# Two more seven-product pairs in each of two FFNs, in runs of two, with the modulation pieces dealt out anew

## The edit

In the second and third FFN eleven pairs instead of nine are made with seven products: pairs 4, 6, 7, 9, 10, 12, 13, 15, 16, 18 and 20. Pairs 7, 10, 13 and 15 use the second set of sum tiles and banks. The modulation pieces of these two FFNs are put into other pairs; of the third FFN's, three move from gate/up pairs into down blocks 2, 5 and 8. The first FFN and all functions stay as they are.

```diff
--- before.py
+++ after.py
@@ -81,15 +81,15 @@
 LATE_UNIT = 15
 X_ONLY = 28
 SEVENS = ((7, 9, 11, 14, 17, 19),
-          (4, 6, 8, 10, 12, 14, 16, 18, 20),
-          (4, 6, 8, 10, 12, 14, 16, 18, 20))
+          (4, 6, 7, 9, 10, 12, 13, 15, 16, 18, 20),
+          (4, 6, 7, 9, 10, 12, 13, 15, 16, 18, 20))
 MODS_GU = ({2: 1, 3: 1, 4: 2, 5: 2, 6: 2, 8: 2, 9: 1, 10: 2, 11: 1, 12: 2, 13: 2, 14: 1, 15: 2, 16: 2, 18: 2, 19: 2, 20: 2},
-           {1: 1, 5: 1, 7: 2, 9: 2, 10: 1, 11: 1, 12: 1, 13: 1, 14: 1, 15: 2, 17: 2, 19: 2, 20: 1},
-           {1: 1, 5: 1, 6: 1, 7: 2, 9: 2, 11: 2, 12: 1, 13: 2, 14: 2, 15: 2, 16: 2, 17: 2, 18: 2, 19: 2, 20: 2})
+           {1: 1, 2: 1, 3: 1, 5: 2, 8: 2, 11: 2, 14: 2, 16: 1, 17: 2, 18: 1, 19: 2, 20: 1},
+           {1: 1, 2: 1, 3: 1, 5: 2, 8: 2, 11: 2, 14: 2, 16: 1, 17: 3, 18: 2, 19: 3, 20: 3})
 MODS_DN = ({0: 1, 1: 1, 2: 1, 3: 1, 4: 1, 5: 1, 6: 1, 7: 1, 8: 1, 9: 1, 10: 1, 11: 1, 12: 2, 13: 1, 14: 1, 15: 1, 16: 1, 17: 1},
            {0: 1, 1: 1, 2: 1, 3: 1, 4: 1, 5: 1, 6: 1, 7: 1, 8: 1, 9: 1, 10: 1, 11: 1, 12: 1, 13: 1, 14: 1, 15: 1, 16: 1, 17: 1},
-           {0: 1, 1: 1, 2: 1, 3: 1, 4: 1, 5: 1, 6: 1, 7: 1, 8: 1, 9: 1, 10: 1, 11: 1, 12: 1, 13: 1, 14: 1, 15: 1, 16: 1, 17: 1})
-SECOND = ((), (), ())
+           {0: 1, 1: 1, 2: 2, 3: 1, 4: 1, 5: 2, 6: 1, 7: 1, 8: 2, 9: 1, 10: 1, 11: 1, 12: 1, 13: 1, 14: 1, 15: 1, 16: 1, 17: 1})
+SECOND = ((), (7, 10, 13, 15), (7, 10, 13, 15))
 HALVES_AT = ({20: (0, 1), 21: (2, 3, 4)},
              {21: (0, 1, 2, 3, 4)},
              {21: (0, 1, 2, 3, 4)})
```

## What the kernel has to compute

```python
D_MODEL, SEQ, CTX_LEN, D_FF, DEPTH, N_MOD = 1024, 256, 256, 2816, 2, 9

def _swiglu(x, w_gu, w_down):
    g, u = jnp.split(x @ w_gu, 2, axis=-1)
    return (jax.nn.silu(g) * u) @ w_down

for l in range(DEPTH):
    mod = (silu_c @ w_mod[l] + b_mod[l]).reshape(B, N_MOD, D_MODEL)
    mod_c = (silu_cc @ w_mod[l] + b_mod[l]).reshape(1, N_MOD, D_MODEL)
    h = h + 0.5 * m[2][:, None] * _swiglu(_modulate(_rms(h, norm_w[l, 0]), m[0], m[1]),
                                          ffn1_w_gu[l], ffn1_w_down[l])
    ...
```

## Where the time went without the edit

| what | us |
|---|---|
| median of 3 runs | 1620.0 (1619.54 to 1620.85) |
| profiled execution, its own time | 1619.6 |
| its span | 1617.9 |
| TensorE (PE) busy | 1607.8 (99%) |
| TensorE weight load (PEld) busy | 1407.4 (87%) |
| VectorE (DVE) busy | 1257.3 (78%) |
| ScalarE (ACT) busy | 697.3 (43%) |
| mean DMA rate | 155 GB/s |

### Profiler output for the unedited kernel

The page is one execution under the profiler, slowest core; times in us unless marked ns, Lnnn a source line. Parts: engine busy times, 40 slices in busy tenths (PEclk is TensorE's granted clock), DMA queues, the critical chain, the costliest instruction groups (busy, mean ns, idle before and its releaser), DMA issues.

```text
span 1617.9 us, 24542 instructions
## 1 busy us (share of the span) xinstructions
PE 1607.8 (99%) x9540; PEld 1407.4 (87%) x9540; DVE 1257.3 (78%) x1926; ACT 697.3 (43%) x1068; POOL 84.6 (5%) x149
## 2 busy tenths in 40 slices
PE   8999999999999999999999999999999999999999
PEld 4889898889878898999988898999988997999888
DVE  5889887888878678788878788888766587887654
ACT  5433233324856454333333154333333275665542
POOL 0000000100000100000000000001000000100000
PEclk9999999999999999999999999999999999999999
DMA  9455554663321223344445434445645332355554
GB/s 378 152 195 176 175 178 149 194 196 105 109 75 53 79 92 118 132 168 156 170 142 189 165 111 133 144 155 200 208 159 205 125 111 82 113 197 182 184 190 148
DMA packets 69615, 250.48 MB, mean 155 GB/s; under 512 B 7552, under 2 KB 8576, under 8 KB 69376
## 3 DMA queue, kind: packets, MB, share of 16 engines
q1 hardware_dynamic: 51072, 181.84, 33.5%
q0 software_dynamic: 18432, 67.12, 11.9%
HBM read 247.88 MB, written 1.05 MB: 154 GB/s over the span
## 4 chain that ended last, share of the span: by engine, by line
PE 95%; DVE 2%; DMA 1%; ACT 1%; issue 0%; DVEq 0%; ACTq 0%
PE ps L1741 28%; PE ps L1742 28%; PE ps L1743 28%; PE ps L1784 3%; PE ps L1832 2%; PE ps L1785 2%; PE ps L1834 1%; PE ps L2153 1%; PE ps L1893 1%; PE ps L2121 1%; DMA raw<-wstream 1%; PE ps L2135 0%; DVE nmax L1548 0%; PE ps L1863 0%; DVE shared_b L1219 0%
## 5 line engine op out<-in xcount | busy, mean ns | idle before, releaser
L1023 DVE TENSOR_TENSOR wlo<-raw,whi 128x1024 fp32r<-128x1024 f32 x320 | 386.6, 1222 | 203.9 <-ACT whi L575 201.3
L1741 PE MATMUL ps<-xh,whi 128*128 128x512 f32 (+1 forms) x1388 | 481.2, 347 | 2.9 <-DVE xl L1227 2.3
L575 ACT ACTIVATE whi<-raw 128x1024 fp32r<-128x1024 f32 x320 | 335.1, 1055 | 341.4 <-PE ps L1743 254.8
L1742 PE MATMUL ps<-xl,whi 128*128 128x512 f32 (+1 forms) x1388 | 473.3, 341 | 0.0
L1743 PE MATMUL ps<-xh,wlo 128*128 128x512 f32 (+1 forms) x1388 | 472.9, 341 | 0.0
L1741 PEld LDWEIGHTS ps<-xh,whi 128*128 128x128 f32 x1388 | 262.8, 189 | 38.9 <-DVE xl L1227 4.4
L1742 PEld LDWEIGHTS ps<-xl,whi 128*128 128x128 f32 x1388 | 263.1, 190 | 29.8 <-issue 0.7
L1743 PEld LDWEIGHTS ps<-xh,wlo 128*128 128x128 f32 x1388 | 262.8, 189 | 30.0
L1742 PE MATMUL ps<-al,whi 128*128 128x512 f32 (+2 forms) x768 | 263.1, 343 | 0.0
L1741 PE MATMUL ps<-ah,whi 128*128 128x512 f32 (+1 forms) x668 | 235.3, 352 | 0.0
L1743 PE MATMUL ps<-ah,wlo 128*128 128x512 f32 (+1 forms) x668 | 234.8, 351 | 0.0
(11 more groups left out here) (218 smaller groups left out, 2442.6 us busy)
## 6 DMA issues: line engine op xcount, KB each, us to landing
raw<-wstream SPq DMA_DIRECT2D x320, 512.0 KB, 3.5
wm<-wmod POOLq DMA_DIRECT2D x128, 512.0 KB, 4.8
wm<-wmod SPq DMA_DIRECT2D x8, 1024.0 KB, 17.0
h<-x_t SPq DMA_DIRECT2D x4, 512.0 KB, 6.8
cb<-cols SPq DMA_DIRECT2D x1, 1024.0 KB, 19.1
out_t<-h SPq DMA_DIRECT2D x8, 128.0 KB, 2.5
K<-cols SPq DMA_DIRECT2D x1, 907.0 KB, 19.6
K<-cols SPq DMA_DIRECT2D x1, 265.5 KB, 2.9
```

Of the source, the lines that this page charges most:

```text
L575: act.activation(whi[:, n % SPL, :, :].rearrange("p a b -> p (a b)"), raw[:, n % RING, :], ACT.Copy)\
L1023: dve.tensor_tensor(wlo[:, n % RING, :, :].rearrange("p a b -> p (a b)"), raw[:, n % RING, :], whi[:, n % SPL, :, :].rearrange("p a b -> p ...
L1741: pe.matmul(out_ap, hi_w, hi_x, start=start, stop=False)
L1742: pe.matmul(out_ap, hi_w, lo_x, start=False, stop=False)
```

## On the chip

The kernel now needs 0.7% more time.

| kernel | median us | lowest to highest |
|---|---|---|
| before | 1619.77 | 1618.59 to 1620.85 |
| changed | 1631.02 | 1629.16 to 1633.24 |

The ratio is 1.007 with a 95% interval of 1.0059 to 1.0082: 11.3 us slower. The profiled execution of the changed kernel took 1629.16 us with a span of 1627.4 us, 9.5 us longer than the span before.

The account below looks back on a forecast made before the run. TensorE was taken to bound the kernel; four converted pairs at 0.84 us save 3.4 us, perhaps 3.2 with rounding, less a few tenths for small holes, giving 1616.8 us as likeliest, range 1615.8 to 1619.6.

Parts of the forecast that it names:

- The gain: Second and third FFN: each of four plain pairs converted to seven products removes 0.84 us from TensorE, 3.4 us in all.
- The feared wait: Eight runs of two seven-product pairs: a 1 us TensorE hole in each costs 8 us, about 1625 us; slower had chance 0.12.
- VectorE 0.5 to 1 us late: In a run of two, VectorE ends the first pair about 0.5 to 1 us late and catches up in the second.
- ScalarE's copy of the second's first product: TensorE needs it about 4.3 us into the second pair; two splits ahead leave an estimated 0.6 us in hand.
- the pieces moved into pairs 2 and 3 and into the third FFN's down blocks should find room: Second and third FFN: VectorE should have room for the moved modulation pieces; no separate size given.
- a few tenths of a us for holes: TensorE's stream: allowance of a few tenths for small new holes, set against the saving.

## Afterwards

### Why the prediction was wrong

**The main cause.** The change is 11.3 us slower because of where it puts the modulation pieces (blocks of 128x1024 that VectorE reduces to columns for later stages), not because of the seven-product pairs (gate/up pairs made with seven half-size products instead of eight). The pieces make VectorE late in three places, and TensorE, which bounds the kernel, stands there for 10.25 us. The new tables of pieces alone, with the seven-product pairs as before, took 1634.0 us against 1619.5, a loss of 14.5 us. The added pairs in the second FFN alone, with its pieces dealt out as in the change but for the one in pair 2, took 1617.17 us against 1619.83, a gain of 0.14% (0.05 to 0.23%).

**The gain was sized right.** The prediction counted on 0.84 us saved for each plain pair (10.91 us) that becomes a seven-product pair (10.07 us). In the changed kernel the pairs take just that, also where two follow each other, and the second FFN without new holes was 1.62 us shorter for two pairs (354.69 instead of 356.31 us), 0.81 us each. The loss fits this without measuring it: it was 14.5 us (95% interval 11 to 17) with the new tables alone and 11.3 us with the four added pairs as well, but the waits on VectorE also differed, 12.0 against 10.3 us.

**The feared wait did not come.** The prediction gave a slower kernel a chance of 0.12, and saw the danger where two seven-product pairs follow each other: VectorE 0.5 to 1 us late at the end of the first, ScalarE's copy of the second's first product then late for TensorE, 1 us lost in each of eight such runs. In the run of pairs 9 and 10 VectorE was 1 us late, the copy ended 0.3 us before it was needed (0.6 us had been estimated), and TensorE waited in none of the eight.

**The step that failed: "the pieces moved into pairs 2 and 3 and into the third FFN's down blocks should find room".** It was not read from rows, and with it the forecast allowed a few tenths of a us for holes, where 10.25 us came. For pair 2 the step is wrong. There VectorE makes the token sums, the sums of activations that the seven products multiply; in the kernel before their low halves (the rests after rounding) ended at 630.69 us, 0.41 us before TensorE needed them at 631.10. A piece of two passes costs VectorE 2.5 us, and TensorE stood for 2.62 us in the second FFN and 1.67 us in the third. With these two pieces moved away both waits were gone and the time fell from 1631.0 to 1625.2 us, though 2.0 us of new waiting appeared ahead of the third FFN's last gate/up pair. For the pieces in pair 3 and in the three down blocks the step held: TensorE did not wait behind them.

**What the prediction left out: three pieces in one pair.** The changed third FFN has three pieces in pairs 17, 19 and 20. Only two buffers hold pieces, and a transfer took 5.1 us from issue to landing (4.4 to 7.0), so VectorE waited 4.4 us for the third piece of pairs 19 and 20 each, and all that VectorE had to do behind it waited too: pair 20's sums, the splits, and the low halves that the first down block reads. That made the hole of 5.96 us. With two, two and one piece in these pairs the hole was gone and the kernel took 1623.5 us. In a kernel with two pieces in each of them (three passes of 1.2 us fewer, less than the hole; pieces elsewhere were moved too) VectorE waited 1.6 us for pieces between 1100 and 1182 us instead of 12.5 us, and the hole was gone as well. The Trainium skill ("DMA: Bandwidth & Descriptors", section "Anatomy of one DMA — SWDGE (gpsimd) path") models a transfer that GpSimd issues as about 2.0 us plus its bytes at 436 GB/s, for 512 KB an estimate of 3.2 us. The trace does not agree: 4.4 us at least in this stretch, beside the weight stream; the measured number decides.

**Holes cost more than their length.** Behind the holes of 2.62 and 5.96 us the granted clock was 0.50 of full, the lower of the two levels, 1.2 GHz. Nine matmuls of 512 columns started 0.43 us apart or more instead of 0.23 us (2 us lost), and thirteen of 256 columns took 2.91 us from start to start instead of 13 x 0.12 = 1.56 us (1.3 us lost). After the hole of 1.67 us the matmuls were 0.12 us apart at once. A hole's length alone does not decide this: in other kernels of this case half clock came behind a wait of 2.01 us, and none behind waits of 2.00 and 2.37 us. The Trainium skill ("TensorE: Matmul & The Clock Gate", section "Wait — 56ns, not 53.3ns?") gives 426.7 ns between matmuls of 512 columns at the lower clock, and the trace agrees (1182.41 to 1182.84 us). For the full clock the section has 215.7 ns; here, with new weights for every matmul, it is 0.23 us.

**The sum.** 10.25 us of holes and 3.3 us at half clock, less four times 0.81 us saved, make 10.3 us, an estimate; the profiled spans differ by 9.5 us and the medians by 11.3 us.

**What stays open.** Whether all 28 seven-product pairs, four more than before, can pay at once. Five pieces more in the third FFN's down blocks made new waits of 4.7 and 1.2 us (1623.0 us), and three more in the second FFN's made 3.6 us (1620.2 us, the time of before). A kernel that is 3.3 us faster than before was not seen. Why some waits brought half clock and others as long did not is open as well.

### What to carry to other kernels

Moving work that is off the critical path is a change of its own: for each new place, look up what stands behind it in the same queue and how long before its need that ended. Here TensorE needed one result 0.41 us after it was ready, and a piece of 2.5 us was put in front of it. Count the buffers as well: with two of them and 5 us per transfer, the third item of a burst waits for its data, and everything behind it in the engine's queue waits with it.

### What the runs showed of the hardware

A pause of TensorE of 2.62 us was followed by 2.9 us at half clock (633.45 us until the 256-column matmuls were again 0.12 us apart, at about 636.4); after 1.67 us of pause the clock stayed full. After 5.96 us of pause half clock lasted 4.0 us.

In the kernel without the third pieces, a pause of 2.01 us was followed by 0.8 us at full clock and then 3.4 us at half (matmuls 0.12 us apart from 633.74 us, 0.21 us apart from 634.50 to 637.70). With the tables of pieces alone, a pause of 2.37 us (ending at 1170.95 us) was followed by full clock throughout.
